# Stick-breaking projections moved into the delta rule's scan and its output norms (fp32 two-block model, one core)

## The chip, the cores and the metric

The kernel runs on one core of a Trainium2 chip. The time is the device time of the whole program in microseconds (us). Engines are named PE (TensorE), PEld (its weight loads), DVE (VectorE), ACT (ScalarE), POOL (GpSimd) and SP (SyncE, here only a DMA queue). They run side by side and wait for each other by semaphores.

## The reference, cut to what matters

One sequence of 512 tokens of width 1024, two blocks. In the first block one projection feeds three mixers:

```python
proj = h @ w_in[l]
(gdn_qkv, gdn_gate, gdn_a, gdn_b, sb_qkv, sc_x, sc_b, sc_c, gates) = jnp.split(proj, SPLIT_POINTS, axis=-1)
y_a = gdn_branch(gdn_qkv, gdn_gate, gdn_a, gdn_b, ...)   # gated delta rule, 4 heads of 128
y_b = stick_breaking_branch(sb_qkv)                        # 8 heads of 64
y_c = short_conv_branch(sc_x, sc_b, sc_c, ...)
```

The delta rule ends in a scan over chunks and a norm of its output (the kernel's chunks have 128 tokens, so there are four):

```python
v_new = u_c - w_c @ state
o_c = q_c @ state + a_c @ v_new
state = state * gl_c + k_c.T @ v_new
...
o = o * rsqrt(mean(o * o) + EPS) * norm_w;  o = o * silu(gate)
```

The stick-breaking branch splits `sb_qkv = h @ w` into q, k, v, forms scores z = q.k/8, a softplus of them, its suffix sums, and the attention from these. The second block (an S5 mixer, latent attention and two SwiGLU networks around them) is not touched.

## The kernel before, in words

All activations lie transposed in SBUF (128 partitions of features, 512 tokens along them). The weights come in 128-column **units** of 8 tiles 128x128 (512 KB), in one fixed order for the whole program. Each unit passes four stations: SP loads it into `w_raw` (two slots, unit u in slot u % 2), ACT rounds it to `w_hi` (`hi`, line 1344), POOL forms the rest `w_lo = w_raw - w_hi` (`lo`, line 1184), and PE multiplies: three matmuls per tile (w_hi by h_hi, w_hi by h_lo, w_lo by h_hi), 24 per unit (`tile`, line 614, or `tokens`, line 845). SP may load unit u when the `lo` of unit u-2 is done. ACT may write `w_hi` of unit u when PE is done with unit u-2 (`w_used`). `hi` of the first stick-breaking unit is made in the gate projection, ahead of the delta rule.

Each engine has its own program, and runs it strictly in the order in which it is written out; nothing is planned at run time. Around the change the order before is:

- **Delta rule, scan** (PE lines 800 to 819). For the chunks c = 0 to 3: `ws` (line 804, from c = 1, bank 6), DVE subtracts it (`vnew`, line 2032), `o` (lines 813 and 814, banks 4 and 5), DVE copies it to `o_t` (line 2034), `ds` (line 818, up to c = 2, banks 2 and 3), DVE updates `S` (lines 2039 and 2042), on which the `ws` of the next chunk waits. ACT, POOL and SP have nothing to do in it.
- **Output norms** (PE line 820, ACT `head_norms` line 1508, DVE line 2046). For each head h: ACT squares `o_t` (line 1384), PE sums the squares over the partitions with a matrix of ones (`stats`, line 700), ACT takes logarithm and exponential (`rooted`, lines 1434 and 1435), DVE scales `o_t` (line 1950) and multiplies by the gate into `val` (line 2050, `put_value`). Then ACT rounds `val` to `y_hi` (line 1348) and POOL forms `y_lo` (line 1189). `val` has two slots, so `put_value` of head h waits for the `y_lo` of head h-2. After the last `y_hi` ACT issues three small loads of constants (`sbc`).
- **Stick-breaking** (PE line 825 on). Two feature units (q and k of head pair 0; lines 834 and 614, banks 0 and 1), four token units (v of all heads, tokens on the partitions; line 845, banks 4 to 7), then four head pairs (`heads`). A pair starts when `sbq` and `sbk` are copied, when all values before it are written (`val_full`, the four of the delta rule among them) and, the first, when DVE has copied the four token banks to `v_all` (line 2087). A pair is: `scores` (lines 854 and 857), a feature unit of the next pair, `suffixes`, a feature unit, `suffixes` (line 868), `outputs` (line 877). ACT computes the softplus of the scores (lines 1521 to 1523). ACT loads a function table at the head of the branch (line 1531) and splits six units (`hi`) behind it; POOL's six `lo` stand behind its four `y_lo`.

Of the kernel before, what the change touches and what calls it, by code (L numbers as in the profile page):

```python
# [10 lines left out]
ALU = mybir.AluOpType  # L11
# [110 lines left out]
def build(nc, t_x, t_par, t_const, t_w, t_pos, t_ssm, t_out, t_scratch_u, t_scratch_y):  # L122
    ctx = ExitStack()
    with ctx:
# [58 lines left out]
        sbq, sbk = at("sbq", 32768, [P, 2, SEQ]), at("sbk", 36864, [P, 2, SEQ])  # L183
        v_all = at("v_all", 40960, [P, 4, SEQ])

# [418 lines left out]
        def _(pe):  # L604
# [91 lines left out]
            def stats(n=KD, bank=7, rows=P):  # L696

                for k in range(n):
# [3 lines left out]
                    stat[0] += 1  # L702

            def delta_rule():
                for j in range(2 * GH):
# [79 lines left out]
                for c in range(NCH):  # L785
                    pe.wait_ge(tu_done, NCH * (LEVELS - 1) + c + 1)
                    if c >= 2:
                        pe.wait_ge(u_copied, c - 1)
                        pe.wait_ge(w_copied, c - 1)
                    if c == 1:  # L790
                        pe.wait_ge(tu_done, NCH * LEVELS)
                    b = 2 + 2 * (c % 2)
                    for h in range(GH):
                        pe.matmul(ps[:, b, cs(h)], Um[:, c, h, :], vb[:, c, h, :], start=True, stop=True)
                    for h in range(GH):
                        mm = pe.matmul(ps[:, b + 1, cs(h)], kbg[:, c, h, :], Um[:, c, h, :], start=True, stop=True)
                    mm.then_inc(uw_done, 1)
                pe.wait_ge(u_copied, NCH)
                pe.wait_ge(w_copied, NCH)
                for c in range(NCH):  # L800
                    if c:
                        pe.wait_ge(s_done, c)
                        for h in range(GH):
                            mm = pe.matmul(ps[:, 6, cs(h)], kbg[:, c, h, :], S[:, h, :], start=True, stop=True)
                        mm.then_inc(ws_done, 1)
                    if c >= 2:
                        pe.wait_ge(o_copied, c - 1)
# [8 lines left out]
                    if c < NCH - 1:  # L816
                        for h in range(GH):
                            mm = pe.matmul(ps[:, 2 + c % 2, cs(h)], kdec[:, c, h, :], new[:, h, :], start=True, stop=True)
                        mm.then_inc(ds_done, 1)
                for h in range(GH):  # L820
                    if h >= 2:
                        pe.wait_ge(l2_root, 2 * GH + h - 1)
                    stats(1, bank=2 + h % 2)

            def stick_breaking():
# [3 lines left out]
                def features(pair, kind):  # L829
# [4 lines left out]
                    tile(u, u, 8, ps[:, (t0 + i) % 2, :], H).then_inc(w_used, 1)  # L834

                def tokens(q):

                    u = u0 + 2 + q
                    split_ready(u)
                    wide = [w[:, u % 2, 0:8, :].rearrange("p (a k) n -> p k a n", k=2) for w in (w_hi, w_lo)]  # L840
                    for c in range(4):
                        out = ps[:, 4 + c, :].rearrange("p (a n) -> p a n", a=4)
                        for k in range(2):
                            for n, (w, o) in enumerate(((0, h_hi), (0, h_lo), (1, h_hi))):
                                mm = pe.matmul(out, o[:, 2 * q + k, cs(c)], wide[w][:, k], start=q == k == n == 0,
                                               stop=q == 3 and k == 1 and n == 2)
                    mm.then_inc(w_used, 1)

# [46 lines left out]

                features(0, 0)
                features(0, 1)
                for q in range(4):
                    tokens(q)
                pe.wait_ge(sbc_in, 48)  # L900
# [279 lines left out]
        def _(pool):  # L1180
# [62 lines left out]
            def delta_rule():  # L1243
                pool.wait_ge(tok_done, NCH)
                for n in range(NCH * LEVELS):
                    c, w = n % NCH, 1 << n // NCH
                    if n >= NCH:
                        pool.wait_ge(dtu_done, n - NCH + 1)
                    pool.memset(halves(Xm[:, c].rearrange("p h n -> p (h n)"), w, 1), 0.0).then_inc(xz_done, 1)
                values("gdn", GH, y_hi[0], y_lo[0])  # L1250

# [60 lines left out]
            def stick_breaking():  # L1312
                u0, v0 = U0["sb"], V0["sb"]
                for u in range(u0 + 1, u0 + 7):
                    lo(u, u)
                for pair in range(SB_PAIRS):
# [18 lines left out]
        def _(act):  # L1335
# [91 lines left out]

            def head_norms(tiles, l0, n, ready=None):

# [7 lines left out]
                act.preload_act_table_set(LN_EXP)  # L1437
                for j, src in enumerate(tiles):
                    squares([src], ready and (lambda k: ready))
                    if j:  # L1440
# [38 lines left out]
            def delta_rule():  # L1479
# [24 lines left out]
                for c in range(NCH):  # L1504
                    act.wait_ge(uw_done, c + 1)
                    act.activation(kbg[:, c].rearrange("p h n -> p (h n)"), ps[:, 3 + 2 * (c % 2), :], ACT.Copy)\
                       .then_inc(w_copied, 1)
                head_norms(all_tiles(o_t, GH), 2 * GH, P, (o_copied, NCH))
                values("gdn", GH, y_hi[0])
                for n in range(3):  # L1510
                    act.dma_start(sbc[:, n, :], t_const[:, (CIX["negtri"] + n) * P:(CIX["negtri"] + n + 1) * P])\
                       .then_inc(sbc_in, 16)

            def stick_breaking():
# [16 lines left out]
                act.preload_act_table_set(LN_EXP)  # L1531
                for u in range(u0 + 1, u0 + 7):
                    hi(u, u, 0)
                for pair in range(SB_PAIRS):
# [321 lines left out]
        def _(dve):  # L1856
# [90 lines left out]
            def head_scale(l, src, scale):  # L1947
# [3 lines left out]
                                                op0=ALU.mult, op1=ALU.mult)  # L1951

            def delta_rule():
                dve.wait_ge(gc_in, 16)
# [72 lines left out]
                for c in range(NCH):  # L2027
# [12 lines left out]
                    else:  # L2040
# [3 lines left out]
                        ins.then_inc(s_done, 1)  # L2044
                    dve.wait_ge(s_done, c + 1)
                for h in range(GH):
                    ins = head_scale(2 * GH + h, o_t[:, h, :], pc("gdn_norm"))
                    ins.then_inc(l2_done, 1)
                    dve.wait_ge(l2_done, 2 * GH + h + 1)
                    put_value(V0["gdn"] + h, V0["gdn"] + h, lambda o: dve.tensor_tensor(  # L2050
                        o, o_t[:, h, :], gsil[:, h, :], ALU.mult).then_inc(val_full, 1))

            def stick_breaking():
                u0, t0, v0 = U0["sb"], T0["sb"], V0["sb"]

                def copy(i):

                    bank, pp = (t0 + i) % 2, i // 2 % 2
                    dve.wait_ge(*u_done(sb_unit(i)))
                    if i % 2 == 0:  # L2060
                        dve.tensor_scalar(sbq[:, pp, :], ps[:, bank, :], 0.125, None, ALU.mult).then_inc(acc_free, 1)
                    else:
                        dve.tensor_copy(sbk[:, pp, :], ps[:, bank, :]).then_inc(acc_free, 1)

# [12 lines left out]

                copy(0)
                copy(1)
                dve.wait_ge(consts_in, 32)  # L2080
                dve.wait_ge(sbc_in, 48)
                dve.tensor_copy(tri[:, :, :], sbc[:, 0:2, :])
                dve.tensor_copy(exact[:, 0, :], ident[:, :]).then_inc(exact_done, 1)
                dve.tensor_copy(exact[:, 1, :], sbc[:, 2, :]).then_inc(exact_done, 1)
                dve.wait_ge(*u_done(u0 + 5))
                for c in range(4):
                    dve.tensor_copy(v_all[:, c, :], ps[:, 4 + c, :]).then_inc(sb_v, 1)
                for pair in range(SB_PAIRS):
                    for n in range(2):
                        softplus(2 * pair + n)  # L2090
                        if pair < SB_PAIRS - 1:
                            copy(2 * pair + 2 + n)
                    dve.wait_ge(sb_o, pair + 1)
# [724 lines left out]
```

## Time and profile before

| | |
|---|---|
| median of 3 runs | 2438.67 us (2428.63, 2438.67, 2440.14) |
| profiled execution, own time | 2435.07 us |
| its span in the trace | 2433.3 us (1.8 us lie around it) |
| mean granted TensorE clock | 0.962 |
| DVE busy | 973.6 us (40%) |
| ACT busy | 786.8 us (32%) |
| POOL busy | 976.6 us (40%) |

The scan lies at 252 to 273 us of the span, the output norms at 273 to 286, the first feature unit at 279 to 285, the second at 293 to 300, the token units at 300 to 322, head pair 0 from 325. A row of a timeline gives start, duration, engine, line, operation, output and inputs, count, and in brackets the idle time of the engine before it and what ended that. The ends of matmuls are modelled: in a row of matmuls the next one starts before the last has ended.

### The profile page before, as it was taken

The numbers are of one execution on the slowest core, as the hardware profiler recorded it, in microseconds if no ns is written. First come the engines' busy times: TensorE is split into PE (matmuls) and PEld (weight loads), VectorE is DVE, ScalarE is ACT, GpSimd is POOL, SyncE is SP. The second block draws the span as 40 slices with busy tenths as digits, with TensorE's granted clock in tenths as the row PEclk, the third lists the DMA queues.
The fourth block names the chain that finished last, engine by engine and source line by source line (L and its number), as shares of the span: only waits on it lengthen the run. The fifth ranks groups of instructions, "written<-read, shape, count | busy, mean of one in ns | idle before, by whom it ended". The sixth has DMA issues, their size and how long they took to land. (4 is left out here: it accounts for less than half of the span.)

```text
span 2433.3 us, 31676 instructions
## 1 busy us (share of the span) xinstructions
PE 2290.9 (94%) x11845; PEld 1763.8 (72%) x11845; DVE 973.6 (40%) x1370; ACT 786.8 (32%) x1202; POOL 976.6 (40%) x505
## 2 busy tenths in 40 slices
PE   6978798999998999999879999999999999999999
PEld 4748576878876788877657788887765447788887
DVE  3837333422215925872562233332245443333300
ACT  3230255222224222222333332222365443322211
POOL 3411244454533633644213355553343003555543
PEclk8988999999999999999999999999998779999999
DMA  2211011232222232443552222232221001223322
GB/s 94 101 35 33 21 61 35 95 100 95 98 79 79 91 113 101 146 144 119 189 204 70 93 95 95 95 103 92 74 87 53 1 1 62 94 95 98 101 96 93
DMA packets 69509, 214.45 MB, mean 88 GB/s; under 512 B 15536, under 2 KB 22576, under 8 KB 67376
## 3 DMA queue, kind: packets, MB, share of 16 engines
q1 hardware_dynamic: 60768, 197.30, 24.4%
q10 hardware_dynamic: 8656, 15.98, 1.8%
q8 instruction: 58, 0.95, 0.2%
q14 instruction: 27, 0.22, 0.0%
HBM read 196.21 MB, written 18.87 MB: 88 GB/s over the span
## 5 line engine op out<-in xcount | busy, mean ns | idle before, releaser
L1184 POOL TENSOR_TENSOR w_lo<-w_raw,w_hi 128x1024 fp32r<-128x1024 f32 (+2 forms) x299 | 765.4, 2561 | 1095.0 <-ACT w_hi L1344 1094.9
L614 PE MATMUL ps<-h_hi,w_hi 128*128 128x512 f32 x1536 | 617.6, 402 | 57.0 <-POOL w_lo L1184 25.9
L1344 ACT ACTIVATE w_hi<-w_raw 128x1024 fp32r<-128x1024 f32 (+2 forms) x299 | 329.7, 1103 | 935.9 <-PE ps L614 884.4
L614 PE MATMUL ps<-h_lo,w_hi 128*128 128x512 f32 x1536 | 605.3, 394 | 0.0
L614 PE MATMUL ps<-h_hi,w_lo 128*128 128x512 f32 x1536 | 604.8, 394 | 0.0
L614 PEld LDWEIGHTS ps<-h_hi,w_hi 128*128 128x128 f32 x1536 | 292.5, 190 | 144.8 <-issue 47.7
L614 PEld LDWEIGHTS ps<-h_lo,w_hi 128*128 128x128 f32 x1536 | 292.9, 191 | 62.6 <-issue 3.9
L614 PEld LDWEIGHTS ps<-h_hi,w_lo 128*128 128x128 f32 x1536 | 292.6, 191 | 62.5
L614 PE MATMUL ps<-e_hi,w_hi 128*128 128x512 f32 x352 | 140.6, 399 | 1.6 <-POOL w_lo L1184 1.6
L614 PE MATMUL ps<-e_hi,w_lo 128*128 128x512 f32 x352 | 140.4, 399 | 0.0
L614 PE MATMUL ps<-e_lo,w_hi 128*128 128x512 f32 x352 | 138.8, 394 | 0.0
L2513 DVE TENSOR_TENSOR sgate<-sgate,rs 128x512 f32<-128x512 f32 x44 | 110.1, 2502 | 43.4 <-ACT sgate L1720 43.4
L2509 DVE TENSOR_TENSOR stage<-ps,rs 128x512 f32<-128x512 f32 x44 | 30.4, 692 | 211.5 <-PE ps L614 197.0
L614 PE MATMUL ps<-f_hi,w_hi 128*128 128x512 f32 x256 | 105.6, 413 | 3.4 <-POOL w_lo L1184 3.4
L614 PE MATMUL ps<-f_lo,w_hi 128*128 128x512 f32 x256 | 101.1, 395 | 0.0
L614 PE MATMUL ps<-f_hi,w_lo 128*128 128x512 f32 x256 | 100.9, 394 | 0.0
L1862 DVE COPY stage<-ps 128x512 f32<-128x512 f32 x36 | 24.9, 692 | 147.7 <-PE ps L614 147.7
L614 PE MATMUL ps<-z_all,w_hi 128*128 128x512 f32 x256 | 82.6, 403 | 0.0
L614 PEld LDWEIGHTS ps<-e_hi,w_hi 128*128 128x128 f32 x352 | 66.1, 188 | 18.9 <-POOL w_lo L1184 2.1
L614 PEld LDWEIGHTS ps<-e_lo,w_hi 128*128 128x128 f32 x352 | 66.1, 188 | 18.3 <-issue 1.4
L614 PEld LDWEIGHTS ps<-e_hi,w_lo 128*128 128x128 f32 x352 | 66.1, 188 | 15.3
L1397 ACT ACTIVATE h_hi<-x,par 128x512 fp32r<-128x512 f32 (+1 forms) x40 | 28.9, 723 | 99.2 <-PE ps L658 36.9
(416 smaller groups left out, 3253.0 us busy)
## 6 DMA issues: line engine op xcount, KB each, us to landing
w_raw<-in_w SPq DMA_DIRECT2D x267, 512.0 KB, 3.5
w_raw<-in_w SPq DMA_DIRECT2D x32, 704.0 KB, 4.1
w_raw<-in_w SPq DMA_DIRECT2D x12, 768.0 KB, 4.4
scratch_l<-stage ACTq DMA_DIRECT2D x16, 256.0 KB, 2.4
scratch_c<-p_buf ACTq DMA_DIRECT2D x8, 512.0 KB, 3.1
l_all<-scratch_l SPq DMA_DIRECT2D x4, 1024.0 KB, 6.0
c_pow<-scratch_c SPq DMA_DIRECT2D x4, 1024.0 KB, 7.4
toep<-scratch_t SPq DMA_DIRECT2D x4, 1024.0 KB, 9.6
```

What stands on the lines that cost most here:

```text
L614: mm = pe.matmul(out, w[:, slot, w0 + k, 0:m], o[:, k0 + k, :], start=first and k == 0 and n == 0, stop=last and k == k_n - 1 and n == 2)
L1184: pool.tensor_tensor(w_lo[:, slot, 0:k_n, :], w_raw[:, slot, 0:k_n, :], w_hi[:, slot, 0:k_n, :], ALU.subtract).then_inc(lo_done, 1)
L1344: act.activation(w_hi[:, slot, 0:k_n, :], w_raw[:, slot, 0:k_n, :], ACT.Copy).then_inc(hi_done, 1)
L1397: act.activation(one(h_hi, i), one(x, i), ACT.Copy, scale=pc(gain, i)).then_inc(xh_done, 1)
L1862: dve.tensor_copy(dst, ps[:, bank, :]).then_inc(acc_free, 1)
L2509: dve.tensor_tensor(stage[:, (g0 + m) % 2, :], ps[:, (t0 + s) % 2, :], rs[:, :], ALU.mult)\
L2513: link(dve.tensor_tensor(sgate[:, m % 2, :], sgate[:, m % 2, :], rs[:, :], ALU.mult))
```

## The change

Four moves, all in the written order of the engines; no arithmetic is added or left out.

1. PE issues the two first feature units in pieces inside the scan: 3 of their 16 tiles behind each `ds`, 2 behind each `ws` from c = 1, which makes 15, and the last one behind the scan. So that the second unit is there, ACT makes its `hi` before the scan ends and POOL its `lo` behind the memsets of the levels.
2. PE issues token unit h ahead of the `stats` of head h. ACT makes the `hi` of that unit (`between`) ahead of the squares of head h; POOL makes `lo` of units 1 to 5 ahead of the four `y_lo`, not behind them.
3. DVE copies the two feature banks and casts the constants between scan and norms, and copies the token banks to `v_all` (`token_values`) behind the scaling of head 2, ahead of its `put_value`. `v_all` moves in SBUF to the place of `gc`.
4. ACT issues the three loads of `sbc` ahead of the norms' table load, when the last `ws` is done (their place overlaps `kbg`). The `hi` of the seventh unit (the q of pair 1) stays behind the table load of the branch.

```diff
@@ PE, delta rule
+                fed = [0]
+
+                def first_features(n):
+                    for n in range(fed[0], min(fed[0] + n, 2 * KD)):
+                        u, t, k = U0["sb"] + n // KD, T0["sb"] + n // KD, n % KD
+                        if k == 0:
+                            split_ready(u)
+                            bank_free(t)
+                        mm = tile(u, u, 1, ps[:, t % 2, :], H, k0=k, w0=k, first=k == 0, last=k == KD - 1)
+                        if k == KD - 1:
+                            mm.then_inc(w_used, 1)
+                        fed[0] = n + 1
...
                         mm.then_inc(ws_done, 1)
+                        first_features(2)
...
                         mm.then_inc(ds_done, 1)
+                        first_features(3)
+                first_features(2 * KD)
+                pe.wait_ge(o_copied, NCH)
                 for h in range(GH):
+                    value_tokens(h)
                     if h >= 2:
                         pe.wait_ge(l2_root, 2 * GH + h - 1)
                     stats(1, bank=2 + h % 2)
@@ PE, stick-breaking
-                features(0, 0)
-                features(0, 1)
-                for q in range(4):
-                    tokens(q)
@@ POOL, delta rule
+                for n in range(1, 6):
+                    lo(U0["sb"] + n, U0["sb"] + n)
                 values("gdn", GH, y_hi[0], y_lo[0])
@@ POOL, stick-breaking
-                for u in range(u0 + 1, u0 + 7):
-                    lo(u, u)
+                lo(u0 + 6, u0 + 6)
@@ ACT, head_norms
                 for j, src in enumerate(tiles):
+                    if between:
+                        between(j)
                     squares([src], ready and (lambda k: ready))
@@ ACT, delta rule
-                head_norms(all_tiles(o_t, GH), 2 * GH, P, (o_copied, NCH))
-                values("gdn", GH, y_hi[0])
+                hi(U0["sb"] + 1, U0["sb"] + 1, 0)
+                act.wait_ge(ws_done, NCH - 1)
                 for n in range(3):
                     act.dma_start(sbc[:, n, :], ...)
+                head_norms(all_tiles(o_t, GH), 2 * GH, P, (o_copied, NCH),
+                           between=lambda h: hi(U0["sb"] + 2 + h, U0["sb"] + 2 + h, 0))
+                values("gdn", GH, y_hi[0])
@@ ACT, stick-breaking
-                for u in range(u0 + 1, u0 + 7):
-                    hi(u, u, 0)
+                hi(u0 + 6, u0 + 6, 0)
@@ DVE, delta rule
+                first_pair()
                 for h in range(GH):
                     ins = head_scale(2 * GH + h, o_t[:, h, :], pc("gdn_norm"))
                     ins.then_inc(l2_done, 1)
+                    if h == 2:
+                        token_values()
```

`value_tokens` is the former `tokens`, unchanged; `first_pair` and `token_values` hold what DVE did at the head of the branch.

## Rows read from the trace of the kernel before

**Rows 1.** The page's first part: busy us, share of the span, instructions.
```profile
PE 2290.9 (94%) x11845; PEld 1763.8 (72%) x11845; DVE 973.6 (40%) x1370; ACT 786.8 (32%) x1202; POOL 976.6 (40%) x505
```

**Rows 2.** Windows: length, busy us and instructions of each engine, PEclk, DMA share, GB/s.
```profile
264.00:266.00 2.00, 2.00 (x11) 2.00 (x11) 0.00 (x0) 0.00 (x0) 0.00 (x0) 0.50 0.00 0
...
293.00:296.50 3.50, 3.50 (x9) 2.73 (x10) 0.00 (x0) 0.00 (x0) 2.09 (x1) 0.50 0.57 161
...
322.00:324.90 2.90, 0.12 (x2) 0.03 (x1) 2.48 (x4) 0.00 (x0) 0.00 (x0) 1.00 0.37 146
```

**Rows 3.** The timeline in the scan, chunks 0 to 2 and its end.
```profile
252.68 1.06 PE L818 MATMUL ps<-vb,kdec 128*128 128x128 f32 x8
...
254.51 1.16 PE L804 MATMUL ps<-S,kbg 128*128 128x128 f32 x8 [0.78 <-DVE S L2039]
...
256.52 0.49 PE L813 MATMUL ps<-qd,S 128*128 128x128 f32 x2 [0.85 <-DVE vnew L2032]
...
258.41 1.06 PE L818 MATMUL ps<-vnew,kdec 128*128 128x128 f32 x8
...
260.69 1.16 PE L804 MATMUL ps<-S,kbg 128*128 128x128 f32 x8 [1.22 <-DVE S L2042]
...
262.79 0.76 PE L813 MATMUL ps<-qd,S 128*128 128x128 f32 x2 [0.94 <-DVE vnew L2032]
...
266.17 1.06 PE L818 MATMUL ps<-vnew,kdec 128*128 128x128 f32 x8
...
272.59 0.69 DVE L2034 COPY o_t<-ps 128x512 f32<-128x512 f32 x1 [2.21 <-PE ps L814]
```

**Rows 4.** The tile w_hi: duration ns min/median/max, first and last start us.
```profile
L845 PE MATMUL ps<-w_hi,h_hi x32: 389/389/389, 300.2 to 321.3; 128*128 128x512 f32 x32
```

**Rows 5.** The timeline in the output norms, first and last head.
```profile
274.00 1.98 PE L700 MATMUL ps<-sq,ones 128*128 128x512 f32 x4 [1.45 <-ACT sq L1384]
...
275.16 0.69 ACT L1434 ACTIVATE stage<-ps,par 128x512 f32<-128x512 f32 x1 [0.70 <-PE ps L700]
275.88 0.63 ACT L1435 ACTIVATE stage<-stage 128x512 f32<-128x512 f32 x1
...
278.93 1.10 PE L700 MATMUL ps<-sq,ones 128*128 128x512 f32 x2 [0.66 <-ACT sq L1384]
...
285.82 0.69 DVE L2050 TENSOR_TENSOR val<-o_t,gsil 128x512 f32<-128x512 f32 x1
```

**Rows 6.** The timeline from the first feature unit to the second.
```profile
279.46 0.80 PE L614 MATMUL ps<-h_hi,w_hi 128*128 128x512 f32 x1
...
286.55 1.33 ACTq L1511 DMA_DIRECT2D sbc<-in_const  x3
288.00 1.28 ACT L1531 ACT_TABLE_LOAD   x1 [0.82 <-issue]
289.29 2.00 ACT L1344 ACTIVATE w_hi<-w_raw 128x1024 fp32r<-128x1024 f32 x2
290.42 4.67 POOL L1184 TENSOR_TENSOR w_lo<-w_raw,w_hi 128x1024 fp32r<-128x1024 f32 x2 [1.57 <-ACT w_hi L1344]
...
292.82 0.79 PE L614 MATMUL ps<-h_hi,w_hi 128*128 128x512 f32 x1 [7.31 <-POOL w_lo L1184]
```

**Rows 7.** DMA issues at 176 to 345 us: line, engine, operation, KB each, us to landing.
```profile
w_raw<-in_w SPq DMA_DIRECT2D x8, 512.0 KB, 3.5
```

**Rows 8.** The timeline at the start of head pair 0.
```profile
324.90 1.13 PE L854 MATMUL ps<-sbq,sbk 64*128 64x512 f32 x4 [2.77 <-DVE v_all L2087]
...
326.23 0.60 ACT L1521 ACTIVATE soft<-ps 128x512 f32<-128x512 f32 x1 [8.38 <-PE ps L857]
...
328.61 0.47 PE L614 MATMUL ps<-h_hi,w_hi 128*128 128x512 f32 x1
...
333.43 0.74 POOL L1320 TENSOR_TENSOR soft_lo<-soft,soft_hi 128x256 fp32r<-128x256 f32 x1 [0.23 <-DVE soft_hi L2068]
...
334.31 0.47 PE L868 MATMUL ps<-soft_hi,tri 128*128 128x512 f32 x1
```

More of the change, by code:

```diff
@@ L183, in build @@
         sbq, sbk = at("sbq", 32768, [P, 2, SEQ]), at("sbk", 36864, [P, 2, SEQ])
-        v_all = at("v_all", 40960, [P, 4, SEQ])
+        v_all = at("v_all", 98304, [P, 4, SEQ])
         soft, att = at("soft", 49152, [P, 2, 1280]), at("att", 59392, [P, 2, 1280])
@@ L702, in stats, with value_tokens @@
                     stat[0] += 1
+            def value_tokens(q):
+                u = U0["sb"] + 2 + q
+                split_ready(u)
+                wide = [w[:, u % 2, 0:8, :].rearrange("p (a k) n -> p k a n", k=2) for w in (w_hi, w_lo)]
+                for c in range(4):
+                    out = ps[:, 4 + c, :].rearrange("p (a n) -> p a n", a=4)
+                    for k in range(2):
+                        for n, (w, o) in enumerate(((0, h_hi), (0, h_lo), (1, h_hi))):
+                            mm = pe.matmul(out, o[:, 2 * q + k, cs(c)], wide[w][:, k], start=q == k == n == 0,
+                                           stop=q == 3 and k == 1 and n == 2)
+                mm.then_inc(w_used, 1)
             def delta_rule():
@@ L797, in delta_rule @@
                     mm.then_inc(uw_done, 1)
+                fed = [0]
[3 more added lines that the diff above has]
+                        if k == 0:
+                            split_ready(u)
+                            bank_free(t)
+                        mm = tile(u, u, 1, ps[:, t % 2, :], H, k0=k, w0=k, first=k == 0, last=k == KD - 1)
+                        if k == KD - 1:
+                            mm.then_inc(w_used, 1)
+                        fed[0] = n + 1
                 pe.wait_ge(u_copied, NCH)
@@ L834, in features @@
                     tile(u, u, 8, ps[:, (t0 + i) % 2, :], H).then_inc(w_used, 1)
[L836 to L847, printed above, removed]
                 def scores(pair):
@@ L1426, in values, with head_norms @@
                     hi_value(v, dst[:, k, :], (val_full, v + 1 - VF[name]))
-            def head_norms(tiles, l0, n, ready=None):
+            def head_norms(tiles, l0, n, ready=None, between=None):
                 def rooted(j):
@@ L1951, in head_scale, with copy_feature, first_pair, token_values @@
                                                 op0=ALU.mult, op1=ALU.mult)
+            def copy_feature(i):
+                bank, pp = (T0["sb"] + i) % 2, i // 2 % 2
+                dve.wait_ge(*u_done(sb_unit(i)))
+                if i % 2 == 0:
+                    dve.tensor_scalar(sbq[:, pp, :], ps[:, bank, :], 0.125, None, ALU.mult).then_inc(acc_free, 1)
+                else:
+                    dve.tensor_copy(sbk[:, pp, :], ps[:, bank, :]).then_inc(acc_free, 1)
+            def first_pair():
+                copy_feature(0)
+                copy_feature(1)
+                dve.wait_ge(consts_in, 32)
+                dve.wait_ge(sbc_in, 48)
+                dve.tensor_copy(tri[:, :, :], sbc[:, 0:2, :])
+                dve.tensor_copy(exact[:, 0, :], ident[:, :]).then_inc(exact_done, 1)
+                dve.tensor_copy(exact[:, 1, :], sbc[:, 2, :]).then_inc(exact_done, 1)
+            def token_values():
+                dve.wait_ge(*u_done(U0["sb"] + 5))
+                for c in range(4):
+                    dve.tensor_copy(v_all[:, c, :], ps[:, 4 + c, :]).then_inc(sb_v, 1)
             def delta_rule():
@@ L2054, in stick_breaking @@
                 u0, t0, v0 = U0["sb"], T0["sb"], V0["sb"]
[L2056 to L2063, printed above, removed]
                 def softplus(a):
@@ L2076, in softplus @@
                         high(n)
[L2078 to L2087, printed above, removed]
                 for pair in range(SB_PAIRS):
@@ L2091, in stick_breaking @@
                         if pair < SB_PAIRS - 1:
-                            copy(2 * pair + 2 + n)
+                            copy_feature(2 * pair + 2 + n)
                     dve.wait_ge(sb_o, pair + 1)
```

## The prediction

> **What bounds the kernel now.** I read the engine table first, then the windows and the timeline around the changed lines, then the first head pair. PE is busy 94% of the span [rows 1], so a gain can only come from PE's idle time or its low clock level, and the stretch from the scan to the first scores has both. In the scan PE stands idle between the small matmuls and DVE's answers: 0.78, 0.85, 1.22 and 0.94 us in the rows shown [rows 3]. Between the two first feature units it waits 7.31 us for POOL's `lo`, whose `hi` stands on ACT behind the norms, three DMA issues and a table load [rows 6]. Before the first scores it waits 2.77 us for the copies to `v_all` [rows 8]. The granted clock falls to 0.50, the lower of its two levels, once in the scan and once behind the 7.31 us wait, and stays at 1.00 over the idle 2.9 us before the scores [rows 2].
>
> The yardstick is the start of the first scores, 324.90 us [rows 8]: from there on all but ACT's start of the pair is unchanged, and the same order of work follows.
>
> **The price of the moved work.** At full clock a 512-column matmul of the projections takes 0.227 us start to start: 32 triples from 300.2 to 321.3 are 21.1 / 31 / 3 [rows 4]. So a tile is 0.68 us, a unit 5.45 us.
>
> **Scan, PE.** The time of a row of eight small matmuls holds about 0.17 us of tail that overlaps what follows (1.06 less 8 x 0.11), so the rooms are 0.95 us behind the first `ds`, 1.02 behind the `ws` of chunk 1, 1.39 behind its `ds` and 1.11 behind the `ws` of chunk 2 [rows 3]; I take the later ones like these last two. Pieces are 2.04 us (three tiles) and 1.36 us (two). The overhang is 1.09 + 0.34 + 2 x 0.65 + 2 x 0.25 = 3.2 us. Each change between kinds of matmul makes its first one some 0.1 us longer (0.47 us where 0.39 is usual [rows 4, 8]); six pieces make 0.6. Against this stands the low level: the `o` part of chunk 1 takes 256.52 to 258.41 = 1.89 us, that of chunk 2, at 0.50, 262.79 to 266.17 = 3.38 us [rows 2, 3]. PE will now be busy nearly without a gap, and I take the 1.49 us as recovered. The scan grows by 3.2 + 0.6 - 1.5 = 2.3 us; bounds: 1.0 if the small matmuls' loads slip in under the pieces, 6 if the fall stays and halves the pieces too. Its last matmul is issued at about 272.4 (0.2 ahead of the copy [rows 3]), now 274.7, and the sixteenth tile ends at 275.4: both feature units, 10.9 us of PE, are done for 3.0 us. POOL's `lo` of the second unit runs in the scan beside DVE operations that read PSUM; I price that at nothing, and the cover is that POOL has no other work there (it is 40% busy over the span [rows 1]); if DVE were held up, it would cost one `lo` at most, 2.3 us [rows 6].
>
> A rule that bears on the recovered 1.5 us: the Trainium skill, "TensorE: Matmul & The Clock Gate" (Part 1), says that throttled is the default and that activity releases it. By it the filled scan stays at the high level and the 1.5 us stand; the trace's two falls after loose work agree with it. Were the fall to come by chance, the sum would be 1.5 smaller.
>
> **From the scan to the first token unit.** ACT now waits for the last `ws`. In chunk 1 that row starts 2.01 us ahead of `o`, which takes 1.89 [rows 3]; counted back from the copy at 272.59 the last `ws` starts at 268.4, its result is there 1.3 us later, and with 2.0 us of the growth ahead of it ACT goes on at 271.7. Three DMA issues and their tail take 286.55 to 288.00 = 1.45 us, the table 1.28, `hi` to the start of `lo` 1.13 and `lo` to PE 2.40 [rows 6]: PE starts token unit 0 at 278.0, 2.6 us after the scan's last tile. Here the three DMA issues, moved ahead of the table load, stand on the path; SP's own queue is not passed by them.
>
> A rule that speaks against this: the Trainium skill, "ScalarE: Activation LUTs" (What ACT_TABLE_LOAD costs), gives a load 1.28 us and a drain of 1.38 us more. In the trace the `hi` starts 1.29 us after the load [rows 6]. With the drain at both loads on the path the gain would be 2.8 us smaller; the measured rows decide, and it is a rival below.
>
> **Token units and norms.** PE: 4 x 5.45 = 21.8 us of tokens and three `stats` between them. A `stats` is two passes of 0.43 us ((1.98 - 0.27) / 4 [rows 5]) and two changes of kind: 1.06 us. The fourth `stats` starts at 278.0 + 21.8 + 3.2 = 303.0. This needs each `lo` in time. The `hi` of token unit 2 stands behind the root of head 0: from the start of `stats` 1.16 us to the logarithm, then 1.35 us, then 1.13 + 2.40 to PE [rows 5, 6], 6.0 us, while PE has `stats`, unit 1 and `stats`, 7.6 us. Slack 1.5 us, the same for unit 3. SP may load unit 2's weights when `lo` of unit 0 is done at 278.0, 3.5 us to landing [rows 7], needed at about 286. Where a wait appears it costs its length.
>
> **From the last statistic to the scores.** ACT's `y_hi`, POOL's `y_lo` and DVE's `put_value` of the last two heads stand behind the last root, since `val` has two slots. Before, this took from 278.93 to 285.82 + 0.69, 7.6 us [rows 5], hidden under the feature units; now it is the path. Copies to `v_all` (2.48 us of DVE [rows 2]) fit under it. The scores start at 303.0 + 7.6 + 0.05 = 310.6, a gain of 14.3 us.
>
> **Head pair 0.** ACT still has the last `y_hi` (0.7 us), the table load (1.28) and the `hi` of the seventh unit (1.0, half of 2.00 [rows 6]) to do: the softplus starts 3.0 us after the scores start, not 1.33 [rows 8]. POOL's `lo` is with PE 0.7 + 1.28 + 1.13 + 2.40 = 5.5 us after it, where PE wants it after 3.71 (324.90 to 328.61 [rows 8]). That is 1.8 us lost. The suffixes then come at +11.2, the softplus with its `soft_lo`, formerly at 334.17 = +9.3 [rows 8], at +10.9: nothing more. PE idles 6.5 us before the scores, so I expect the low level there, as behind the 7.31 us wait, where it lasted some 3.5 us [rows 2, 6]; the scores then end at about +5.5, just hidden under the same wait. Bounds: 0 to 2 us more.
>
> **Sum.** 14.3 - 1.8 = 12.5 us. Own time of the profiled execution 2435.07 (span 2433.3 and 1.8 around it) gives 2422.6. The median before lies 3.6 us above that execution, and by it the sum gives 2426.2; the three runs spread over 11.5 us. I say 2424.
>
> **Rivals.**
> *Less at the low level.* The scan keeps its fall, which doubles some pieces, or the gap before token unit 0 starts it. For it: the scan fell while PE was busy much of the time [rows 3]. Against: the 2.9 us gap left it at 1.00 [rows 2]. Price 3 to 6 us: gain 6 to 9, about 2429.
> *Each table load costs more than its row.* A drain behind a load, of about another load's length (1.28 us [rows 6]) at each of the two loads now on the path, takes 2.6 us: 2425 on the profiled time. Against: `hi` follows the load at once [rows 6]. The skill's page named above is the one that speaks for it.
> *More than summed.* Pieces slip in with less overhang (the waits begin earlier by the tail and the loads are ahead), and the seventh unit's wait is shorter. Gain 15 to 18, about 2420. For it: every overhang was counted in full.
> *Splitting becomes the bound.* The change does its moves, but PE waits in front of each token unit, because root, `hi` and `lo` come after one another on ACT and POOL. It decides once the slack of 1.5 us is gone, or a landing takes over 8 us. With the 6.0 us chain behind each unit lengthened by 3 or 4 us at three units the gain is 2 to 6: about 2434. Against: 3.5 us to landing [rows 7].
> *Slower: token units at the low level throughout.* The token units are cut by fp32 `stats` and short waits; if the clock stays at 0.50 over them, a unit takes twice 5.45, four cost 21.8 more, net 9.3 slower: 2446. It decides from 2.3 units on (12.5 / 5.45). For it: two falls so near [rows 2]. Against: PE has 96% busy time there by my sum, more than where it fell.
>
> **How the numbers follow.** The forecast (gain 9.5 to 14.5) gets 0.46, more than summed 0.18, less at the low level 0.15, dearer tables 0.02, splitting bound 0.12, slower 0.07. What a measurement of this kernel can tell from no change is about 0.5%, 12.2 us, and the forecast sits on that line. Faster by over 0.5%: half of the forecast's 0.46 and a little for the spread of runs, all of the 0.18, and 0.05 of the rest: 0.48. Slower by over 0.5% needs the last rival almost whole: 0.06. Within: 0.46. The range reaches from a gain of 18 seen from the profiled time, with spread downward, to the splitting bound: 2413 to 2437.
>
> **What would show it.** In the trace after: both feature units end at about 275 and the scan's copy of `o_t` comes 2 to 2.5 us later; clock 1.00 in the scan; token unit 0 starts at about 278 with `lo` as its releaser; no wait over 0.3 us between the token units; DVE's last `val` releases the scores at about 311, after some 6.5 us of idle PE; the first feature unit of pair 1 waits for `lo` some 1.8 us or, at the low level, hardly. Wrong would be: waits in front of token units 2 and 3, clock under 1.00 in the token stage, scores after 314, or a second pair shifted by another amount than the first.

## The result and the profile after

The changed kernel takes 2422.24 us (median of 8 runs, 2409.79 to 2427.08), the kernel before 2437.05 us (8 runs, 2419.14 to 2442.64). The ratio is 0.9939, 95% interval 0.9915 to 0.9963, so 14.9 us less (9 to 21). Timed again beside other kernels it was 2423.64 us, ratio 0.9951 [0.9935, 0.9968]. The profiled execution has an own time of 2418.42 us and a span of 2416.6 us.

Two spans of 2.4 ms are a blunt instrument: they differ by 16.7 us here. I use a **yardstick** instead, the stretch from the first `o` matmul of the scan to the first scores of head pair 1. All that the change touches lies in it, but for ACT's `hi` of the second feature unit, which starts 0.3 us ahead of it. It is 348.66 - 251.68 = 96.98 us before and 335.85 - 252.70 = 83.15 us after, 13.8 us less. What remains of the 16.7 us lies outside: the scan starts 1.0 us later, the stretch between short convolution and latent attention is 0.6 us longer, and latent attention (first score to last output) takes 140.0 instead of 144.5 us. In a second profile of the kernel before attention took 140.0 us, and in one of the changed kernel 144.4 us, so that part is chance and not the change. The other two parts move as much by themselves: in the eleven other profiles of this study the scan starts at 250.4 to 256.3 us, and the time from the first output projection of the three mixers to latent attention is 1366.6 to 1370.5 us, with 1366.5 and 1367.1 in these two. Against the second profile of the kernel before (98.29 us) the gain on the yardstick is 15.1 us.

The engine table of the changed kernel hardly moves; it answers to [rows 1]:

```profile
PE 2282.9 (94%) x11845; PEld 1759.6 (73%) x11845; DVE 976.1 (40%) x1370; ACT 786.8 (33%) x1202; POOL 977.7 (40%) x505
```

The windows of the changed kernel (length, busy us and instructions of PE, PEld, DVE, ACT, POOL, then PEclk, DMA share, GB/s) answer to [rows 2]:

```profile
252.00:276.00 24.00, 22.93 (x152) 20.55 (x152) 8.76 (x18) 4.15 (x5) 2.80 (x2) 1.00 0.11 31
278.00:303.50 25.50, 25.42 (x104) 19.45 (x104) 6.83 (x10) 6.90 (x10) 7.80 (x3) 1.00 0.27 83
303.50:310.45 6.95, 0.18 (x1) 0.03 (x1) 4.87 (x7) 3.31 (x6) 3.49 (x3) 0.78 0.00 0
310.45:313.45 3.00, 3.00 (x8) 1.14 (x10) 0.00 (x0) 2.97 (x4) 2.24 (x3) 0.50 0.00 0
313.45:316.45 3.00, 3.00 (x21) 1.39 (x18) 1.12 (x2) 2.58 (x6) 2.36 (x2) 0.88 0.00 0
```

The scan and the token stage are full, at clock 1.00. PE's idle time in this stretch is now in two places, 2.45 us ahead of the first token unit and nearly all of 303.5 to 310.45. In the second the clock falls (0.78 over that window) and stays low over the start of the scores. The timeline in and behind the scan, one chunk and the handover, answers to [rows 3, 6]:

```profile
260.72 1.06 PE L845 MATMUL ps<-vnew,kdec 128*128 128x128 f32 x8
...
261.54 0.48 PE L614 MATMUL ps<-h_hi,w_hi 128*128 128x512 f32 x1
...
263.68 1.05 PE L830 MATMUL ps<-S,kbg 128*128 128x128 f32 x8
...
264.49 0.48 PE L614 MATMUL ps<-h_hi,w_hi 128*128 128x512 f32 x1
...
271.79 1.33 ACTq L1528 DMA_DIRECT2D sbc<-in_const  x3
...
273.15 1.28 ACT L1452 ACT_TABLE_LOAD   x1 [19.66 <-issue]
...
274.44 1.06 ACT L1359 ACTIVATE w_hi<-w_raw 128x1024 fp32r<-128x1024 f32 x1
...
274.96 0.69 DVE L2076 COPY o_t<-ps 128x512 f32<-128x512 f32 x1 [2.43 <-PE ps L841]
...
275.58 4.76 POOL L1198 TENSOR_TENSOR w_lo<-w_raw,w_hi 128x1024 fp32r<-128x1024 f32 x2 [19.63 <-ACT w_hi L1359]
...
278.08 0.47 PE L713 MATMUL ps<-w_hi,h_hi 128*128 128x512 f32 x1 [2.45 <-POOL w_lo L1198]
```

The pieces (line 614) stand directly behind `ds` (line 845) and `ws` (line 830), with no idle time in brackets. Then PE waits 2.45 us for the `lo` of the first token unit. From `ds` to the next `ws` it is now 2.96 us (260.72 to 263.68), before 2.28 (258.41 to 260.69 [rows 3]).

The end of the norms and the start of head pair 0 in the changed kernel, against [rows 5, 8]:

```profile
302.67 1.02 PE L700 MATMUL ps<-sq,ones 128*128 128x512 f32 x2
...
302.86 2.48 DVE L1993 COPY v_all<-ps 128x512 f32<-128x512 f32 x4 [3.35 <-PE ps L713]
...
303.72 0.69 ACT L1449 ACTIVATE stage<-ps,par 128x512 f32<-128x512 f32 x1 [4.99 <-PE ps L700]
...
304.44 0.63 ACT L1450 ACTIVATE stage<-stage 128x512 f32<-128x512 f32 x1
...
304.98 1.13 ACT L1363 ACTIVATE y_hi<-val 128x512 fp32r<-128x512 f32 x2
...
305.67 2.48 POOL L1203 TENSOR_TENSOR y_lo<-val,y_hi 128x512 fp32r<-128x512 f32 x2 [9.52 <-ACT y_hi L1363]
...
307.04 1.66 DVE L2095 TENSOR_TENSOR val<-o_t,gsil 128x512 f32<-128x512 f32 x1 [1.69 <-POOL y_lo L1203]
...
309.40 0.69 DVE L2095 TENSOR_TENSOR val<-o_t,gsil 128x512 f32<-128x512 f32 x1
...
310.45 2.08 PE L872 MATMUL ps<-sbq,sbk 64*128 64x512 f32 x4 [6.77 <-ACTq L1550]
...
312.06 1.06 ACT L1359 ACTIVATE w_hi<-w_raw 128x1024 fp32r<-128x1024 f32 x1
...
313.03 0.58 ACT L1541 ACTIVATE soft<-ps 128x512 f32<-128x512 f32 x1
...
313.20 2.36 POOL L1198 TENSOR_TENSOR w_lo<-w_raw,w_hi 128x1024 fp32r<-128x1024 f32 x1 [0.76 <-ACT w_hi L1359]
...
315.90 0.48 PE L614 MATMUL ps<-h_hi,w_hi 128*128 128x512 f32 x1
```

The last statistic starts at 302.67. Root, `y_hi`, `y_lo` and `val` follow one another over three engines; the last `val` is written at 310.1, and PE's scores start at 310.45 (the profile names an ACT queue event as releaser, by its time; the wait written there is for `val_full`). Then the first feature unit of pair 1 starts 5.45 us behind the scores, with no idle time in brackets although POOL's `lo` ended at 315.56. So PE was busy with slow scores when `lo` came.

### The profile page after: what moved, and what is told of

Read it like the earlier page. It is cut to its first block and busy times, and to the rows that moved or that the text cites. A ratio compares the mean times of both kernels' runs of the same rounds, so it can differ in the third digit from the quotient of the medians.

```text
span 2416.6 us, 31677 instructions
## 1 busy us (share of the span) xinstructions
PE 2282.9 (94%) x11845; PEld 1759.6 (73%) x11845; DVE 976.1 (40%) x1370; ACT 786.8 (33%) x1202; POOL 977.7 (40%) x505
## 5 line engine op out<-in xcount | busy, mean ns | idle before, releaser
L1203 POOL TENSOR_TENSOR f_lo<-val,f_hi 128x512 f32 (+1 forms) x32 | 42.5, 1328 | 45.8 <-ACT f_hi L1363 45.8
```

What stands on the lines that cost most here:

```text
L1203: pool.tensor_tensor(low, val[:, s_v % 2, :], hi, ALU.subtract).then_inc(val_lo, 1)
```

## The experiments

All start from the changed kernel unless said otherwise; of their edits the main lines are shown. In each I read the yardstick ("stretch"), its two parts, which are the time from the first `o` to the first scores (S) and head pair 0 (P, scores to scores), and the granted clock where it fell. The first seven edited kernels were run once each, and their whole times (2416.82 to 2434.33 us) are not used to compare them: those of one kernel differ by up to 23.5 us.

| kernel | S | P | stretch |
|---|---|---|---|
| before | 73.22 | 23.76 | 96.98 |
| before, second profile | 71.93 | 26.36 | 98.29 |
| changed | 57.75 | 25.40 | 83.15 |
| changed, again | 57.74 | 25.41 | 83.15 |
| pieces only | 69.19 | 23.76 | 92.95 |
| token units only | 62.35 | 27.64 | 89.99 |
| first `hi` early | 55.43 | 27.72 | 83.15 |
| seventh unit early | 57.78 | 25.38 | 83.16 |
| idle time filled | 59.47 | 24.99 | 84.46 |
| both of these | 57.84 | 23.75 | 81.59 |
| no chain behind the last statistic | 53.77 | 25.14 | 78.91 |
| and first `hi` early | 51.41 | 25.25 | 76.66 |
| and the last wait filled | 51.44 | 23.78 | 75.22 |

**Only the pieces in the scan.** Token units, their `hi` and `lo` and the copies to `v_all` go back behind the norms.

```diff
                 for h in range(GH):
-                    value_tokens(h)
...
+                for q in range(4):
+                    value_tokens(q)
                 pe.wait_ge(sbc_in, 48)
...
```

> The changed kernel with the token units and their splitting put back behind the output norms; only the feature units' pieces stay in the scan. Yardstick for all four: the stretch from the first o matmul of the scan to the first scores matmul of head pair 1 (before 96.98 us, after 83.15 us). Theory (PE stands idle through the norms and the splitting behind them, whoever's work it is): scan as in the changed kernel, PE then waits some 14 us behind the last statistic for the lo of the first token unit, the clock falls to 0.50 there, token units end some 20 us later than after; stretch about 92 us. Rival (the pieces in the scan carry most of the gain, the tokens were only moved): about 86 us.

Measured: stretch 92.95 us, whole program 2430.14 us in its one run. The first token matmul of this kernel and the clock behind it:

```profile
292.65 0.79 PE L713 MATMUL ps<-w_hi,h_hi 128*128 128x512 f32 x1 [11.90 <-POOL w_lo L1199]
```
```profile
292.65:296.40 3.75, 3.75 (x9) 2.98 (x10) 0.00 (x0) 0.00 (x0) 2.28 (x1) 0.50 0.56 149
```

PE finished both feature units in the scan and then waited 11.9 us (some 14 were expected) for the same splitting chain that had cost it 7.31 us before [rows 6]. Of 10.9 us of moved work 4.0 us are left as gain, and some 1.3 of these are the fall of the clock in the scan that the first profile of the kernel before had and its second had not (S 73.22 and 71.93). The rival is out.

**Only the token units between the norms.** The two calls inside the scan are left out, so that both feature units run behind it.

```diff
-                        first_features(2)
...
-                        first_features(3)
                 first_features(2 * KD)
```

> The changed kernel with no pieces inside the scan: both feature units run whole behind it, then token units between the norms as in the changed kernel. Theory (the pieces fill room that stood idle): scan 1.4 us shorter or, with the low level of before in its third chunk, about as before; 10.9 us of features behind it, no 2.5 us wait for the first token unit's lo; stretch about 90 us, and a granted clock under 0.70 somewhere in the scan. Rival (the wait of the first token unit and the chain behind the norms set the end, the pieces bring nothing): 84 us or less. If the fall of the clock in the scan before was chance, it is not seen here.

Measured: stretch 89.99 us, a gain of 7.0 us. The first token unit has its `lo` in time. But the theory's fall of the clock in the scan did not come, and the clock fell elsewhere. The scan of this kernel, with all its idle gaps, and its scores:

```profile
254.00:274.00 20.00, 13.29 (x106) 12.10 (x105) 7.75 (x16) 2.83 (x3) 2.36 (x1) 1.00 0.12 37
...
317.24:320.24 3.00, 3.00 (x8) 1.15 (x10) 0.00 (x0) 2.97 (x4) 2.24 (x3) 0.50 0.00 0
320.24:323.24 3.00, 3.00 (x16) 1.27 (x12) 1.12 (x2) 2.09 (x5) 2.36 (x2) 0.50 0.00 0
323.24:326.24 3.00, 3.00 (x12) 2.06 (x9) 1.15 (x4) 2.84 (x9) 1.20 (x2) 0.50 0.59 175
```

The clock stayed at 1.00 in the loose scan, and behind the 6.8 us wait it lay at 0.50 for 9 us rather than the 3.7 us of the changed kernel: pair 0 took 27.64 us. That the stretch came out at the expected 90 us is luck, since these two misses nearly cancel. The two parts alone give 4.0 and 7.0 us, together 13.8. Most of what is missing from the sum, 2.2 us, is the longer low level in this run's pair 0; up to the first scores (S) the parts give 4.0 and 10.9, together 15.5, and some 1.3 of each of the three is the fall in the first profile's scan.

**The first token unit's `hi` early.**

```diff
                 hi(U0["sb"] + 1, U0["sb"] + 1, 0)
+                hi(U0["sb"] + 2, U0["sb"] + 2, 0)
                 act.wait_ge(ws_done, NCH - 1)
...
```

> The changed kernel with the hi of the first token unit made by ACT ahead of its wait for the last ws, the three DMA issues and the table load. Theory (these stand on the path of the first token unit): PE's 2.45 us wait ahead of it goes, stretch 80.6 us. Rival (the unit's weights, slot or w_used come no earlier, or the output norms' squares come too late): 83 us.

Measured: the 2.45 us wait is gone and the scores come 2.3 us earlier in the stretch (55.43 against 57.75), as the theory says. The stretch is 83.15 us all the same, not the expected 80.6: the low level behind the 6.8 us wait lasted 9 us this time, as in the run above, and took 2.3 us in pair 0. So the wait was removed, and a longer slow time took the gain back; whether the one brought the other is not shown (see the last section). The clock over its scores:

```profile
306.04:309.04 3.00, 3.00 (x8) 1.14 (x10) 0.00 (x0) 2.97 (x4) 2.24 (x3) 0.50 0.00 0
309.04:312.04 3.00, 3.00 (x16) 1.28 (x12) 1.12 (x2) 2.05 (x5) 2.36 (x2) 0.50 0.00 0
312.04:315.04 3.00, 3.00 (x12) 2.06 (x9) 1.14 (x4) 2.84 (x9) 1.16 (x2) 0.50 0.53 175
```

**The seventh unit early.** Its `hi` stands ahead of the last root, its `lo` behind those of the other units, and the second table load is left out.

```diff
                 act.sem_inc(sb_att, 8)
-                act.preload_act_table_set(LN_EXP)
-                hi(u0 + 6, u0 + 6, 0)
...
```

> The changed kernel with the second table load left out (the same table set is in place) and hi and lo of the seventh unit made ahead of the last norm, so that neither stands ahead of the first softplus or feature unit of pair 0. Theory A (the low clock level behind PE's 6.8 us wait sets the 5.45 us from scores to the feature unit, lo was only hidden under it): the feature unit still starts about 5.4 us after the scores, the stretch stays at 83 us or 82.8. Theory B (ACT and POOL set it): the feature unit starts 3.7 us after the scores, stretch 81.4 us.

Measured: 83.16 us, theory A. The feature unit starts 5.45 us behind the scores (316.29 against 310.84), although `lo` is long there:

```profile
300.15 2.39 POOL L1198 TENSOR_TENSOR w_lo<-w_raw,w_hi 128x1024 fp32r<-128x1024 f32 x1 [3.61 <-ACT w_hi L1358]
...
316.29 0.48 PE L614 MATMUL ps<-h_hi,w_hi 128*128 128x512 f32 x1
```

**The idle time filled.** 26 spare matmuls behind the last statistic.

```diff
+                pe.wait_ge(acc_free, T0["sb"] + 2 + CREDIT)
+                for n in range(26):
+                    pe.matmul(ps[:, 1, :], h_hi[:, 0, 0:P], h_hi[:, n % KD, :], start=True, stop=True)
```

> The changed kernel with 26 spare matmuls (a tile of h_hi by h_hi into the free bank 1, 5.9 us of PE) put behind the last statistic, into the 6.8 us in which PE waits for the last val; their result is not used, nothing is left out. Yardstick: the stretch from the first o matmul of the scan to the first scores of head pair 1 (after 83.15), and the step from the first scores to the first feature matmul of pair 0 (after 5.45). Theory (the low level that follows the idle time sets this step, POOL's lo is hidden just under it): granted clock 1.00 over the scores, the feature unit now waits for lo, which comes 5.15 us behind the scores; step 5.2, stretch 82.9. Rival (spare work takes the place of nothing and delays the scores): 83.5 or more.

Measured: clock 1.00 over the scores, and the feature unit now waits for `lo`, 5.15 us behind the scores (expected 5.2). Its first feature unit of pair 1, then the clock at its first token unit and over its scores:

```profile
315.53 0.50 PE L614 MATMUL ps<-h_hi,w_hi 128*128 128x512 f32 x1 [1.25 <-POOL w_lo L1201]
```
```profile
276.30:280.00 3.70, 3.70 (x12) 2.95 (x13) 2.46 (x3) 0.00 (x0) 2.24 (x1) 0.70 0.54 150
...
310.38:313.40 3.02, 3.02 (x20) 1.28 (x20) 0.00 (x0) 2.99 (x4) 2.26 (x3) 1.00 0.00 0
```

The stretch is nevertheless 84.46 us, not 82.9: in this execution the clock fell at the first token unit (0.70 in the window from 276.3), and the scores came 1.7 us later for it. The code up to there is that of the changed kernel, whose clock read 1.00 in the same place. So this number by itself says nothing on the spare work; the step from the scores does.

**Both at once.** The spare matmuls and the seventh unit early.

> Both edits at once: the 26 spare matmuls, and the seventh unit's hi and lo made ahead of the last norm with no second table load. Theory (two covers lie over each other, each edit alone gains nearly nothing): clock 1.00, step from scores to the feature unit 3.7 us as in the kernel before, head pair 0 takes 23.8 us as before, stretch 81.5. Rival (something else makes pair 0 1.6 us longer): 82.9 or more.

Measured: step 3.71 us, pair 0 23.75 us, stretch 81.59 us. This is the run that settles the start of pair 0: the late `lo` and the slow scores lie over each other, 5.1 and 5.45 us; taking one away leaves the other (pair 0 takes 25.38 or 24.99 us, against 25.40), and both together give 1.6 us.

```profile
303.00:309.98 6.98, 6.09 (x28) 4.71 (x26) 4.85 (x7) 3.33 (x6) 3.55 (x3) 1.00 0.19 67
309.98:313.00 3.02, 3.02 (x20) 1.28 (x20) 0.00 (x0) 1.93 (x4) 1.98 (x2) 1.00 0.00 0
```

**No chain behind the last statistic.** PE issues the last statistic ahead of the last token unit, ACT makes two `y_hi` between the norms, DVE copies to `v_all` last. The seventh unit's `hi` moves ahead too, and the second table load is left out.

```diff
                 for h in range(GH):
-                    value_tokens(h)
+                    if h < GH - 1:
+                        value_tokens(h)
...
                     stats(1, bank=2 + h % 2)
+                value_tokens(GH - 1)
...
```

> The changed kernel with the chain behind the last statistic taken off the path: PE issues the last statistic ahead of the last token unit; ACT makes y_hi of heads 0 and 1 between the norms; DVE copies the token banks behind the last val; the seventh unit's hi stands between the last two y_hi, and the second table load is left out. Theory (PE's 6.77 us wait is that chain, 7.8 us behind the last statistic): PE waits only some 2.8 us for the copies to v_all, as in the kernel before, without a fall of the clock; scores 3.9 us earlier, pair 0 at 23.8 us, stretch about 77.7. Rival (splitting on ACT and POOL becomes the bound between the token units): a wait in front of the last token unit, stretch 80 or more.

Measured: scores 4.0 us earlier in the stretch (53.77 against 57.75; expected 3.9), released by the copies to `v_all` after 2.77 us. There is no wait ahead of the last token unit, so the rival is out. Pair 0 takes 25.14 us and the stretch 78.91, not 23.8 and 77.7, since the clock fell even so:

```profile
301.90:304.67 2.77, 0.00 (x1) 0.04 (x1) 2.48 (x4) 0.00 (x0) 2.77 (x3) 1.00 0.00 0
304.67:307.67 3.00, 3.00 (x10) 0.94 (x10) 0.00 (x0) 1.30 (x3) 0.84 (x1) 0.62 0.31 85
```

**The kernel before, a second profile.**

> The kernel before, a second profile. If the fall of the clock in its scan belongs to its loose work, the o part of chunk 2 takes 3.4 us again; if it was chance, 1.9 us and the stretch is 95.5 instead of 96.98 us. What differs in the latent attention (160 us at a granted clock of 0.77) shows how far the span moves from execution to execution for reasons that lie outside the change.

Measured: its scan keeps 1.00 (its last `o` starts 18.95 us behind the first, in the first profile 20.48), but its scores, behind the same 2.8 us wait as in [rows 8], fall to 0.50 for 6 us:

```profile
260.00:266.00 6.00, 3.85 (x32) 3.49 (x31) 2.50 (x6) 0.00 (x0) 0.00 (x0) 1.00 0.00 0
319.40:322.28 2.88, 0.11 (x1) 0.03 (x1) 2.48 (x4) 0.00 (x0) 0.00 (x0) 0.91 0.37 149
322.28:325.30 3.02, 3.02 (x8) 1.14 (x10) 0.00 (x0) 0.65 (x2) 0.00 (x0) 0.50 0.00 0
325.30:328.30 3.00, 3.00 (x16) 1.27 (x12) 1.12 (x2) 1.89 (x4) 0.50 (x1) 0.50 0.00 0
```

So one and the same kernel has S 1.3 us shorter without the fall in the scan and pair 0 2.6 us longer with a fall there, and its yardstick moves by 1.3 us.

**Both waits away.** The kernel without the chain behind the last statistic, now with the first token unit's `hi` early, and the changed kernel again beside it, in five rounds.

> The edits of the run without idle time behind the last statistic, and the hi of the first token unit ahead of ACT's wait, DMA issues and table load. Theory (both waits of PE are independent, and with no long wait left the clock stays at 1.00): stretch about 75.4 us, 7.7 less than the changed kernel's, and the whole program about 7.7 us faster than the changed one, 20 to 22 us faster than before. Rival (the clock's falls fall elsewhere and give it back, as in the run with that hi alone, whose pair 0 took 2.3 us more): stretch 77 or more, the whole program within 3 us of the changed kernel.

> The changed kernel again, beside the run above and the kernel before on one chip: a ratio of about 0.994, stretch 83.2 us (or up to 85.4 if the low level behind the 6.8 us wait lasts 6 us, as in two of the runs so far, rather than 3.5).

Measured: stretch 76.66 us, 6.5 less than the changed kernel's 83.15; the whole program 2417.58 us, ratio to before 0.9922 [0.9904, 0.9939], against 2423.64 us and 0.9951 [0.9935, 0.9968] for the changed kernel: 6.1 us between the medians. The intervals just overlap; the stretch is the firmer evidence. The theory had asked for 75.4 us, 7.7 us less and a clock of 1.00. The two waits are independent as it says (S falls by 6.3 us), but the clock fell over the scores again, and pair 0 took 25.25 us. The whole program gained 19.1 us on the kernel before, not 20 to 22.

**And the last wait filled.** Eleven spare matmuls behind the last token unit.

> The run with both waits taken away, and 11 spare matmuls (2.5 us, into the free bank 1) in PE's last wait, the 2.8 us for the copies to v_all. Theory (this wait is near the length at which the clock falls or doesn't: it fell behind it in three profiles of five, and cost up to 2.6 us of pair 0): the clock stays at 1.00 over the scores, pair 0 takes 23.8 us, stretch 75.2 instead of 76.66 us, whole program about 1.5 us faster than without. Rival (the low level comes from the short waits further ahead too): granted clock under 1.00 over the scores, no difference.

Measured: the scores of this kernel run at full speed, released after 0.28 us:

```profile
307.75 1.13 PE L877 MATMUL ps<-sbq,sbk 64*128 64x512 f32 x4 [0.28 <-DVE v_all L2010]
```

Pair 0 takes 23.78 us and the stretch 75.22 us, expected 75.2. The program takes 2413.78 us, ratio 0.9907 [0.9885, 0.993], 20.8 us less than before and the best of the study. The 1.4 us against the kernel without the spare matmuls are seen in the stretch alone; the two ratios' intervals overlap widely.

## Why the prediction held, and where it did not

**The forecast.** It said 2424 us and a gain of 12.5 us in one execution; 2422.24 and 13.8 us (by the yardstick, first profile) were measured. Its chances put the gain on the line between faster and within 0.5%; the two timings, 0.61% and 0.49%, lie on either side of it.

**Room in the scan: size a little off.** The overhang of the six pieces was summed as 3.2 us and measures 3.1 with the changes of kind in it (2.96 - 2.28 = 0.68 behind a `ds`, expected 0.65). The 0.6 us that was added for these changes is the mis-sized term. A piece's first matmul does take 0.1 us longer, but the small matmuls ahead of it hand over 0.81 us after their start (263.68 to 264.49), where 8 x 0.11 was counted, and `o` is some 0.1 us shorter without a wait ahead of it. Against the scan of before at full clock (18.95 us from first to last `o`) that of the changed kernel is 21.84, 2.9 us longer, where 3.8 were expected. Against the first profile, which had the fall, the time from the first `o` to the last copy of `o_t` grew by 1.4 us (20.91 to 22.26), where 2.3 were forecast.

**The low level in the scan: the step that failed.** The 1.5 us were taken as recovered because PE would be busy. They are in the measured gain, since the profile that I read had the fall and the new one had not, but this is luck and not shown to be the change: the loose scan without pieces and the second profile of the kernel before have no fall either. In all, one of three loose scans had a fall, and none of the ten with pieces; that is too few to say that the pieces keep the clock up. If the undisturbed parts of the two profiles before are put together (71.93 and 23.76, 95.69 us), the change gains 12.5 us, where the forecast's sum without the 1.5 is 11.0; the difference is mostly the 0.9 us of the scan above and the 0.4 us of the token units below. The prediction named this possibility and priced it at the same 1.5 us, but as the exception.

**From the scan to the first token unit: right.** 2.45 us of wait, expected 2.6; the early `hi` took it away. A word on the table load. On the path ACT goes on 1.29 us after the start of a load both times (273.15 to 274.44, 310.77 to 312.06), as in [rows 6], and the row decided rightly. The Trainium skill, "ScalarE: Activation LUTs" (What ACT_TABLE_LOAD costs), puts 1.38 us of drain on top of the load for a switch to a different set. The two loads on the path are no such switch, since ACT uses only functions of the one set there. Where the program does switch, from a logarithm to its first sigmoid, the trace has no drain either: ACT goes on 1.30 us after the load's start, and the load follows the logarithm at once.

```profile
42.08 0.63 ACT L1491 ACTIVATE stage<-stage 8x512 f32<-8x512 f32 x1
42.72 1.28 ACT L1492 ACT_TABLE_LOAD   x1
44.02 0.63 ACT L1492 ACTIVATE b_rows<-stage 8x512 f32<-8x512 f32 x1
...
310.77 1.28 ACT L1551 ACT_TABLE_LOAD   x1
```

**Token units and norms: right.** Four units and three statistics were to end 25.0 us behind the first token matmul; 278.08 to 302.67 is 24.6. There is no wait in front of any unit, so the rival of splitting as the bound did not come. The chain behind the last statistic was to take 7.65 us and takes 7.8; the run that moved it confirms it as the cause of the 6.77 us wait. One us of it is DVE's: the third `val` takes 1.66 us beside POOL's `y_lo` and the fourth 0.69 (rows above).

**Head pair 0: right size, half the cause.** I expected 1.8 us lost to the late `lo`, with slow scores just hidden under it. Measured are 1.64 us, and it is the other way round by 0.3 us: the slow scores set it and `lo` is hidden. Either edit alone brought at most 0.4 us, both 1.6. The bound of up to 2 us more was needed, and a little narrow: in two kernels with the same wait pair 0 took 27.64 and 27.72 us, 3.9 and 4.0 above 23.76, where the bound was 3.8.

**The rivals.** Token units at the low level throughout did not occur; one execution had a short fall there (1.7 us), so the mechanism exists, at less than a tenth of the price. Of the rival with less at the low level, the fall in the scan with pieces came in none of ten profiles. Dearer table loads are out by the rows above, and splitting as the bound by the token stage without waits. "More than summed" is where the stretch leans: 1.3 us more than forecast, 0.9 of it from the scan's overhang.

## What to carry to other kernels

Independent matmuls fit into the gaps of a serial scan at a small part of their price when the pieces are about as long as the gaps: here 15 tiles, 10.2 us of work, made the scan 2.9 us longer, and the sixteenth came behind it. Then look at what each engine has queued behind the place where the work ended before, since the next unit's splitting and a value chain over three engines became the two waits. Where two delays of the same length lie over one step, each hides the other, and they must be taken away together; edits of a few microseconds are better judged on a marked stretch of the trace, over several profiles, than on the whole time.

## What the runs showed of the hardware

- The granted clock is not a function of the code alone. The kernel before had a fall in the scan and none at the 2.8 us wait ahead of its first scores in one profile, and the other way round in the second. Over all kernels this wait went with a fall in three profiles of five. With the 2.45 us wait at the first token unit one profile of six had a fall, all with the same code up to there. In a PE wait of 6.8 us the clock fell in all five profiles without spare matmuls, and stayed low behind it for 3.7 us in three and for 9 us in two. The two are the kernels in which the first token unit does not wait, the three have the 2.45 us wait there; whether that matters is open. In pair 0 a fall cost 1.4 to 4.0 us against 23.76. The Trainium skill, "TensorE: Matmul & The Clock Gate" (Part 1), says that the number of matmuls issued at the lower level varies from run to run of one kernel; the two profiles of the kernel before agree, with no slow scores in one and some 6 us of them in the other.
- With spare matmuls in the wait the clock stayed at 1.00 over the scores in all three kernels that had them, one profile each. They gained 1.6 and 1.4 us where the time behind was PE's (83.16 to 81.59 and 76.66 to 75.22). For the 2.8 us wait this is weak evidence, since without them the clock stayed up in two profiles of five.
- DVE operations that read and write SBUF alone took longer beside a subtraction on POOL. The cast of the 128x128 constant took 2.41 us beside POOL's `lo` and ended 0.1 us behind it, against 0.22 us alone; copies out of PSUM beside POOL's work kept their 0.69 us. The cast was off the path, but `val` took 1.66 us for 0.69 beside `y_lo` on it. The row of the cast in the changed kernel:

```profile
278.01 2.41 DVE L1987 CAST exact<-ident 128x128 bf16<-128x128 f32 x1
```
